# TensorE's block loop of the routed experts closes behind the gate/up product in place of behind the transposes of h, and both expert numbers are loaded first in the body

### What is the reference?

```python
def expert_block(args):
    tok_blk, e = args
    xb = hf[tok_blk]                                    # 128 x 1024, gathered
    return (jax.nn.silu(xb @ exp_gate[e]) * (xb @ exp_up[e])) @ exp_down[e]   # hidden 256

y = lax.map(expert_block, (buf_tok.reshape(n_blocks, MOE_BLOCK), block_expert))
routed = jnp.zeros((N, D), jnp.float32).at[buf_tok].add(
    y.reshape(P, D).astype(jnp.float32) * buf_w[:, None])
```

### What was edited?

On TensorE alone, the body of the loop is turned round. It used to run up(b), transposes(b + 1), down(b - 1), turn(b); now it runs transposes(b), down(b - 2), turn(b - 1), up(b). Written out over all blocks, the matmuls come in the same order as before. The place of the loop's end, with its branch and the If, moves from between turn and up to between up and transposes. The two register loads of expert numbers, formerly one ahead of `up` and one ahead of `down`, now both stand at the top of the body, ahead of the transposes.

```diff
-                def up(b, u):
-                    e = expert_of(pe, b)
-
+                def up(b, u, e):
...
-                def down(b):
-                    e = expert_of(pe, b)
+                def down(b, e):
...
                 def body(b, q, i):
-                    up(b, q % 2)
-                    transposes(b + 1, (q + 1) % AHEAD, i + 1 + (q + 1) // AHEAD)
+                    e = expert_of(pe, b)
+                    if type(b) is not int or b > 1:
+                        e_down = expert_of(pe, b - 2)
+                    transposes(b, q, i + 1)
+                    if type(b) is not int or b > 1:
+                        down(b - 2, e_down)
                     if type(b) is not int or b:
-                        down(b - 1)
-                    turn(b)
-
-                transposes(0, 0, 1)
+                        turn(b - 1)
+                    up(b, q % 2, e)
+
                 count = blocks(pe, body)
-                down(count - 1)
+                transposes(count, 0, count // AHEAD + 1)
+                down(count - 2, expert_of(pe, count - 2))
+                turn(count - 1)
+                down(count - 1, expert_of(pe, count - 1))
```

### What does the profiler show before the change?

One profiled execution on the slowest core, in us unless ns is written; L12 is line 12 of the kernel. 1 busy time (PEld: TensorE's weight loads), 2 busy tenths in 40 slices (PEclk: granted clock), 3 DMA queues, 4 the chain that ended last, 5 costly groups with the idle time before them and its releaser, 6 DMA issues. The chain is left out here.

```text
span 3631.3 us, 55897 instructions
## 1 busy us (share of the span) xinstructions
PE 3100.3 (85%) x14810; PEld 2558.5 (70%) x14811; DVE 1700.1 (47%) x2974; ACT 1391.8 (38%) x2160; POOL 1074.6 (30%) x1242
## 2 busy tenths in 40 slices
PE   7898759999699579966684999999999999999990
PEld 6786548878587457745573888888888878888870
DVE  3111345444576125535643555555456555455436
ACT  2100125435343125522012545555455555455442
POOL 1000010000022001212474444455455554444434
PEclk9999879999899799977797999999999999999995
DMA  3221160201465412233245787887878888778755
GB/s 128 75 71 54 70 220 28 74 22 34 141 192 164 138 48 81 82 125 118 76 122 215 216 237 216 248 243 230 235 233 255 276 246 237 223 226 234 215 133 204
DMA packets 187055, 579.32 MB, mean 160 GB/s; under 512 B 34506, under 2 KB 66130, under 8 KB 159698
## 3 DMA queue, kind: packets, MB, share of 16 engines
q1 hardware_dynamic: 126098, 368.79, 29.1%
q0 software_dynamic: 55216, 186.28, 21.4%
q10 hardware_dynamic: 5648, 23.07, 1.7%
HBM read 425.30 MB, written 152.77 MB: 159 GB/s over the span
## 5 line engine op out<-in xcount | busy, mean ns | idle before, releaser
L101 PE MATMUL exp_gu<-exp_gu_hi,exp_xt_hi 128*128 x1280 | 516.2, 403 | 48.6 <-DVE exp_xt_lo L2227 40.6
L103 PE MATMUL exp_gu<-exp_gu_hi,exp_xt_lo 128*128 x1280 | 502.2, 392 | 0.0
L102 PE MATMUL exp_gu<-exp_gu_lo,exp_xt_hi 128*128 x1280 | 500.1, 391 | 0.0
L2217 DVE TENSOR_TENSOR exp_gu_lo<-exp_raw_gu,exp_gu_hi (+1 forms) x128 | 293.4, 2293 | 287.5 <-ACT exp_gu_hi L2150 285.3
L101 PEld LDWEIGHTS exp_gu<-exp_gu_hi,exp_xt_hi 128*128 128x128 f32 x1280 | 242.0, 189 | 106.7 <-issue 61.3
L2150 ACT ACTIVATE exp_gu_hi<-exp_raw_gu (+1 forms) x128 | 244.7, 1912 | 109.9 <-issue 82.5
L579 PE MATMUL attn_s_ps<-attn_k_t,attn_q_t 128*128 128x256 f32 (+1 forms) x768 | 265.5, 478 | 24.6 <-DMA attn_v_dil<-v 24.6
L103 PEld LDWEIGHTS exp_gu<-exp_gu_hi,exp_xt_lo 128*128 128x128 f32 x1280 | 241.0, 188 | 52.4
L2286 POOL DMA_INDIRECT acc<-exp_out,exp_put_rows x160 | 261.8, 1636 | 49.9 <-issue 45.9
L102 PEld LDWEIGHTS exp_gu<-exp_gu_lo,exp_xt_hi 128*128 128x128 f32 x1280 | 241.6, 189 | 45.7
L101 PE MATMUL exp_y<-exp_dn_hi,exp_ht_hi 128*128 x640 | 264.7, 414 | 5.1 <-DVE exp_ht_lo L2232 5.1
(11 more groups left out here) (335 smaller groups left out, 6433.0 us busy)
## 6 DMA issues: line engine op xcount, KB each, us to landing
exp_raw_gu<-in_exp_gate SPq DMA_DIRECT2D x64, 1024.0 KB, 5.1
exp_raw_gu<-in_exp_up SPq DMA_DIRECT2D x64, 1024.0 KB, 9.4
exp_raw_dn<-in_exp_down SPq DMA_DIRECT2D x64, 1024.0 KB, 10.1
o<-attn_o_sb SPq DMA_DIRECT2D x48, 256.0 KB, 2.1
mix_o_in<-o SPq DMA_DIRECT2D x48, 256.0 KB, 5.7
xv_x_in<-in_x SPq DMA_DIRECT2D x16, 512.0 KB, 3.7
attn_v_dil<-v SPq DMA_DIRECT2D x8, 1024.0 KB, 17.9
mix_x_in<-in_x SPq DMA_DIRECT2D x16, 512.0 KB, 4.4
```

The lines of the kernel that those rows point to most:

```text
L101: pe.matmul(out, a_hi, b_hi, start=first, stop=False)
L102: pe.matmul(out, a_hi, b_lo, start=False, stop=False)
L103: return pe.matmul(out, a_lo, b_hi, start=False, stop=last)
L2217: dve.tensor_tensor(by_chunk(gu_lo, s, part), raw_chunk(s, part), f32(by_chunk(gu_hi, s, part)), ALU.subtract).then_inc(gu_cut, 1)
```

### What were the times without the change?

| what | value |
|---|---|
| median of 3 runs | 3639.0 us (3635.04 to 3642.09) |
| the profiled execution: its own time, its span | 3632.92 us, 3631.3 us |
| granted clock, mean of the span | 0.933 |
| TensorE busy, whole span | 3100.3 us (85%) |
| TensorE busy in 2000 to 2500, 2500 to 3000, 3000 to 3500 us | 488.17, 482.44, 486.79 us, at granted clock 1.00 |
| VectorE busy in the same three stretches | 259.19, 275.60, 254.27 us |
| ScalarE busy in the same three stretches | 256.96, 272.40, 250.59 us |

### Did it help?

New time over old: 0.9966, so close to no change.

| what | before | after |
|---|---|---|
| median of 20 runs | 3638.92 us (3633.33 to 3646.01) | 3625.5 us (3619.16 to 3638.14) |
| ratio, 95% interval | | 0.9966 (0.9959 to 0.9974), 12.4 us less by it |
| profiled execution: its time, its span | 3632.92 us, 3631.3 us | 3625.04 us, 3623.1 us |
| granted clock, mean of the span | 0.933 | 0.932 |
| TensorE busy, three stretches of 500 us from 2000 us | 488.17, 482.44, 486.79 us | 491.38, 489.37, 490.37 us |

A forecast was written before the change was run, and what follows sets the result against it. TensorE was taken as the bound of the experts' stage, busy about 97% of it. From 3639 us, less 8 (late h), plus 1 (second load), less 2 (other passes), it came to 3630 us, range 3610 to 3643 us.

The forecast's parts named there:

- the loop's end behind a late wait for h: On TensorE, the branch is done only once h is there, so the queue cannot run ahead; moving the wait saves 8 us.
- the register loads: Behind the branch, ahead of the transposes: the second load may cost 1 us or so in all.
- the surplus where h is late: At the loop's end ahead of the gate/up product: about 0.5 us at perhaps 16 of 39 passes, 8 us, gone.
- every loop's end costs 0.68 us, 26 us in all: Ahead of the gate/up product every four blocks: a gap of about 0.68 us, 39 times, read from 10.05 against 9.37 us.
- The 2 us that the prediction gave to the other passes: At passes where h is not late, somewhat more of the loop's end may be hidden, 2 us saved.
- the plain gap would stay, now ahead of the transposes: At the loop's new end, about 0.65 us stays, as the queued matmuls have the same length; VectorE catches up during it.
- the two loads in series: Behind the branch, ahead of the transposes: 0.5 us more per pass, 20 us, giving 3651 us; slower overall had chance 0.15.

### Why was the prediction right, and which steps of it were wrong?

The forecast was 3630 us, 9 us faster than before, and 3625.5 us were measured, 12.4 us faster by the ratio. The step that the forecast was built on, the loop's end behind a late wait for h, is borne out, but by itself it is not the measured gain. Two other steps were wrong and cancelled, and the register loads were mis-sized, so that the sum came this near is in part luck.

**The main cause.** Some words first: of the 152 blocks from block 8 on, 60 are late blocks, in which VectorE also forms the low part of the next expert's weights and so comes late with h and with the low part of x. The surplus of a block is its time over the 9.37 us of an undisturbed one. The first block of a pass is the one ahead of whose gate/up product the old loop's end lies. TensorE's instruction stream stops at the wait for h, which lets the two transposes of h begin, and whatever stands between this wait and the next gate/up product is done only after it. Before, one register load stood there in every block, and in every fourth also the loop's end. Where VectorE is late with h, this showed: the product began 1.89 us behind the end of h at the loop's end, and it begins 1.32 us behind it with nothing in between, when the low part of x is the last wait. The change has moved both away, to a place behind 24 matmuls that wait for nothing late, where the queue is some 4.5 us ahead and hides them (an estimate from a kernel with six loads there, which was too much by 0.1 to 0.3 us). Moving the loop's end alone is not enough: with the load left behind the wait the kernel took 3635.3 us (ratio 0.9991, 0.9978 to 1.0004, not clear of noise); with the load for the gate/up product moved as well, and only the one for the output product left in its old place, it took 3623.32 us (0.9959, 0.9944 to 0.9973).

**Right: the surplus where h is late.** The prediction gave it 0.5 us at 16 passes, 8 us. It was 0.57 us (1.89 less 1.32) at 18 of the passes 2 to 39, and the surplus of these 18 blocks fell by 9.0 us, from 21.7 to 12.7 us. Closing the loop just ahead of the wait for h in place of just behind it, with nothing else moved, brought the surplus of all first blocks down from 25.7 to 12.9 us, which shows that it is this wait and not the surroundings. That kernel took 3633.14 us, though, 5.0 us less than the one before, because the surplus of its other blocks rose by 8.4 us, in part where the register load, still behind the wait, took long.

**Wrong: that every loop's end costs 0.68 us, 26 us in all.** This was read from one block of 10.05 us. It was an exception: of the 20 loop's ends at which VectorE was in time, 13 cost nothing (the block takes 9.37 us), and all 20 together cost 4.0 us. An unhurried h leaves 2.3 us until the next product is due, and a load and a loop's end take 1.89 us of it. The seven that cost 0.21 to 0.75 us, the block of 10.05 us among them, are those in which GpSimd starts a gather of tokens about while the load is made, and the load elsewhere takes longer in just such blocks. So the 0.68 us go with a long load on top of the loop's end; no run moved the gather to prove it. The 2 us that the prediction gave to the other passes were 4.1 us.

**Wrong: that the plain gap would stay, now ahead of the transposes.** After the change the transposes follow the last gate/up matmul by the same 0.23 us with or without the loop's end between. Only at the exit from the loop does it show. These two errors cancelled, since there was no general gap to keep.

**Mis-sized: the register loads.** The prediction gave the second load 1 us in all and the first no weight. A load costs 0.80 us behind a late wait (2.69 us from h to the product with two loads, 1.89 us with one, both with the loop's end). With both loads first in the body but the loop's end where it was, the kernel took 3688.23 us, 50 us more than the one before. The prediction feared that the two loads in series would lengthen the gap ahead of the transposes, 20 us in all; there they cost nothing that the trace shows, but in series behind the wait for h they do. And the load has a share in the gain that the prediction did not see: with the loop's end moved and the load left behind the wait, the product still came 0.49 to 1.01 us behind the low part of x in 18 of 60 late blocks; with that load put first it came 0.18 or 0.19 us behind it in all 60. What moving the load alone would bring, with the loop's end left behind the wait, was not run.

**Not foreseen: 3.4 us given back at the exit.** The eight empty passes of the loop now stand ahead of the last transposes, and these begin with 2.65 us of idle time ahead of them, at a lower granted clock. In the traces the blocks gain 14.4 us, the first eight lose 0.6 us, and the stage gains 10.4 us.

**Left open.** A load sometimes takes up to 1.0 us longer than the usual 0.80 us (an estimate: 1.14 us from h to the low part of x, plus 1.01 us at the most, less the 1.13 us of an ordinary load). That it is the load is shown by moving it. Where the load stands behind the wait for h in the middle of a pass, it takes long where GpSimd starts a gather 0.30 to 0.33 us ahead of the end of h, but no run moved the gather, so why is not shown. The kernel before has as many such blocks in the middle of a pass (17) as the kernel with only the loop's end moved, but less delay in them (7 blocks with 0.49 us or more in place of 15); why was not tried. Moving the loop's end alone saved 13.1 us in the first blocks of the passes; 6.4 us went back in the other blocks, 3.4 of them at long loads, 0.4 us in the first eight blocks and 2.8 us at the exit, which leaves 3.5 us in the trace.

### What carries over to other kernels?

Find the wait of an engine that is satisfied last, and keep control work (here a loop's end and a register load) out of the stretch between it and the next instruction that matters; put it behind a long run of instructions that wait for nothing late. A loop's end or a load has no fixed price: one load more behind the late wait made this kernel 50 us slower, and two loads with the loop's end behind 24 matmuls cost nothing that the trace shows. Look also at what an emptied loop does at its exit. Sort the blocks by their place in the pass and by whether a neighbour is late before a gap is multiplied by the number of passes, and compare starts of the same instruction, since one odd block looks like a rule; then ask what every engine did in the odd one.

### What did the runs show of the hardware?

- A register load from SBUF on TensorE, with its register work, takes 0.80 us of its instruction stream (2.69 us with two loads less 1.89 us with one), and up to 1.0 us more (an estimate). The Trainium skill (DMA: Bandwidth & Descriptors, Latency and other measured facts) gives a floor of about 600 ns for `tensor_load`, which I take to be this load; the traces agree in that they show more, 0.80 us.
- The long loads stand beside the start of a gather by GpSimd: with the load behind the wait for h and the loop's end moved away, the 21 late blocks with such a start have 0.27 to 1.01 us from the low part of x to the product, the other 39 have 0.19 or 0.20 us.
- The end of this loop, with its If, takes 0.76 us there (2.69 us less 1.93 us, both with two loads).
- TensorE's stream was about 4.5 us ahead of the array behind 24 matmuls of 512 columns (an estimate, from six loads with and without the loop's end). Two loads and a loop's end there leave no mark: the transposes follow by the same 0.23 us.
- After 2.65 us without a matmul at the exit the mean granted clock over the next 5 us was 0.66 (1.00 ahead), and a matmul of 512 columns took 0.63 us in the records in place of 0.39.
